# PEER block on one core: eight dense tokens become gathered rows, the v stage turned round and streamed in pairs

## What was changed

Eight of the 256 dense tokens leave both dense streams, whose products then have 248 columns. The 128 slots of each of them are spread over 16 partitions: partition 8 g + t takes the slots 8 g to 8 g + 7 of token t. Eight more gathers of u rows (`mu`) and eight of v rows (`mv`) serve all of them, and one product with a selecting matrix sums the partitions of a token. The indices and weights take this form by way of DRAM (`m_index`, `m_weight`). The v stage is turned round: the tile of v is the stationary operand and HBUF (128x248) the moving one, so the result has channels on partitions and is transposed back at the end. v is loaded as 64 pairs of tiles (1 MB, 8 KB in one piece) through three places; the last four pairs use two of them, as the third takes back the dense residual (`x_kept`). UV has 7 places instead of 8.

```diff
-RING = 8
+RING = 7
 LAG = 44
 MORE = 8
 HB = NB // 2
@@ -36,7 +36,12 @@
 UNIT = 2 * TOPK
 NUNIT = HB * NSLOT // UNIT
 NTOK = 4
-NGRP = HT // NTOK
+XM = 8
+MG = P // XM
+TD = HT - XM
+NGRP = TD // NTOK
+LASTV = 3
...
+        m = q - LATE * UNIT - 4
+        if 0 <= m < 2 * XM and m % 2 == 0:
+            s.append(("mu", m // 2))
+        if m == 2 * XM - 2:
+            s.append(("mH", 0))
+        if m == 2 * XM + 4:
+            s += [("mhg", 0), ("mw", 0)]
+        if 0 <= m - 2 * XM - 8 < XM:
+            s.append(("mv", m - 2 * XM - 8))
...
-        HBUF = BIG[:, :].rearrange("p (j t) -> p j t", t=HT)
+        HBUF = BIG[:, 0:NKEY * TD].rearrange("p (j t) -> p j t", t=TD)
...
+        if j == 6:
+            o += on("my", 0)
+        if j == 8:
+            o += on("my", 1)
...
+        PAIRS = [T8[:, 0, :, :].rearrange("p c n -> p (c n)"), Y[:, HB:NB, :].rearrange("p b n -> p (b n)"),
+                 X[:, HB:NB, :].rearrange("p b n -> p (b n)")]
+        NP = len(PAIRS)
+        LASTX = NKEY // 2 - 5
+
+        def pair_place(m):
+
+            return m % NP if m <= LASTX else (m - LASTX - 1) % 2
+
+        PAIR_PLACE = [pair_place(m) for m in range(NKEY // 2)]
+        PAIR_FILL = [PAIR_PLACE[:m + 1].count(k) for m, k in enumerate(PAIR_PLACE)]
+
+        def v_place(j):
+
+            return PAIRS[PAIR_PLACE[j // 2]][:, j % 2 * DM:(j % 2 + 1) * DM]
+
+        def v_arrived(j):
+
+            return v_in[PAIR_PLACE[j // 2]], 16 * PAIR_FILL[j // 2]
...
+                if j == 46:
+                    sp.wait_ge(mi_ready, 1)
+                    sp.dma_start(m_index, MB[:, :]).then_inc(m_away, 16)
+                    sp.dma_start(m_weight, G[0:XM, HB, :]).then_inc(m_away, 16)
+                if j == 48:
+                    sp.wait_ge(m_away, 32)
+                    sp.dma_start(MIDX[:, :], m_index.rearrange("t (g k) -> g t k", k=XM)).then_inc(m_in, 16)
...
-            v_j = v.rearrange("(i j) n -> j i n", j=NKEY)
-            for j in range(NKEY):
-                if j < NS:
-                    sp.wait_ge(hd_full, NKEY - (NKEY - 1 - j) % NS)
+            v_pair = v.rearrange("(i m j) n -> m i (j n)", j=2, m=NKEY // 2)
+            for m in range(NKEY // 2):
+                k = PAIR_PLACE[m]
+                if m < 2:
+                    sp.wait_ge(hd_full, NKEY - 2 + 2 * m)
+                elif m == 2:
+                    sp.wait_ge(gb_full, NGRP)
+                    sp.wait_ge(x_away, 16)
                 else:
-                    if j == NS:
-                        sp.wait_ge(hd_full, NKEY)
-                        sp.wait_ge(sc_away, 16)
-                        sp.dma_start(SC_BACK[:, 1:4, :].rearrange("p a n -> p (a n)"), away).then_inc(sc_back, 16)
-                    if j == 2 * NS:
-                        sp.wait_ge(gb_full, NGRP)
-                        sp.wait_ge(x_away, 16)
-                        sp.dma_start(X[:, HB:NB, :].rearrange("p b n -> p (b n)"), x_kept).then_inc(x_back, 16)
-                    sp.wait_ge(vd_full, j - NS + 1)
-                sp.dma_start(STREAM[j % NS], v_j[j]).then_inc(v_in[j % NS], 16)
+                    last = max(n for n in range(m) if PAIR_PLACE[n] == k)
+                    sp.wait_ge(vd_full, 2 * last + 2)
+                sp.dma_start(PAIRS[k], v_pair[m]).then_inc(v_in[k], 16)
+                if m == 2:
+                    sp.wait_ge(hd_full, NKEY)
+                    sp.wait_ge(sc_away, 16)
+                    sp.dma_start(SC_BACK[:, 1:4, :].rearrange("p a n -> p (a n)"), away).then_inc(sc_back, 16)
+                if PAIR_PLACE[m] < 2 and m == LASTX + 2:
+                    sp.wait_ge(vd_full, 2 * LASTX + 2)
+                    sp.dma_start(X[:, HB:NB, :].rearrange("p b n -> p (b n)"), x_kept).then_inc(x_back, 16)
...
-                        last = nc.tensor.matmul(PS[(i + 2) % 4][:, 0:HT], ub[:, c, :], T8[:, 1, c, :],
+                        last = nc.tensor.matmul(PS[(i + 2) % 4][:, 0:TD], ub[:, c, :], T8[:, 1, c, XM:HT],
                                                 start=(c == 0), stop=(c == KC - 1))
                     last.then_inc(hd_full, 1)
+                elif step == "my" and i:
+                    pe.wait_ge(my_full, 1)
+                    for c in range(KC):
+                        last = nc.tensor.transpose(PS[5 + c // 4][:, c % 4 * P:(c % 4 + 1) * P],
+                                                   YM[:, c * P:(c + 1) * P], IDENT)
+                        if c % 4 == 3:
+                            last.then_inc(my_full, 1)
                 elif step == "sel":
                     pe.wait_ge(sel_ready, i + 1)
...
-            def v_half(j, t, n):
-                return nc.tensor.matmul(PS[4 + 2 * t + n][:, :], HBUF[:, j, t * P:(t + 1) * P],
-                                        STREAM[j % NS][:, n * HALF:(n + 1) * HALF], start=(j == 0),
-                                        stop=(j == NKEY - 1), skip_group_check=True)
-
-            def v_products(j, t):
-                for n in range(2):
-                    last = v_half(j, t, n)
-                return last
-
-            pe.wait_ge(gm_done, NGRP - 2)
-            pe.wait_ge(gc_done, sum(g < NGRP - 2 for g in COPIED))
-            for j in range(3):
-                pe.wait_ge(v_in[j], 16)
-                v_products(j, 0)
+            def v_chunk(j, c):
+                at = c % 2 * HT
+                return nc.tensor.matmul(PS[4 + c // 2][:, at + XM:at + HT], v_place(j)[:, c * P:(c + 1) * P],
+                                        HBUF[:, j, :], start=(j == 0 and c % 2 == 0), stop=(j == NKEY - 1), skip_group_check=True)
+
+            def back_to_tokens(bank):
+                pe.wait_ge(ot_done, bank + 1)
+                for c in (2 * bank, 2 * bank + 1):
+                    for b in range(HB):
+                        last = nc.tensor.transpose(PS[2 * b + c // 4][:, c % 4 * P:(c % 4 + 1) * P],
+                                                   OT[:, c, b * P:(b + 1) * P], IDENT)
+                last.then_inc(ot_full, 1)
+
             pe.wait_ge(gm_done, NGRP)
             pe.wait_ge(gc_done, len(COPIED))
-            for j in range(3):
-                v_products(j, 1).then_inc(vd_full, 1)
-            pe.wait_ge(ge_done, NKEY)
-            pe.wait_ge(gw_done, len(WEIGHED))
-            for j in range(3, NKEY - 2):
-                pe.wait_ge(v_in[j % NS], 16 * (j // NS + 1))
-                for t in range(HB):
-                    last = v_products(j, t)
+            for j in range(NKEY - LASTV):
+                if j == 3:
+                    pe.wait_ge(ge_done, NKEY)
+                    pe.wait_ge(gw_done, len(WEIGHED))
+                pe.wait_ge(*v_arrived(j))
+                for c in range(KC):
+                    last = v_chunk(j, c)
                 last.then_inc(vd_full, 1)
-            for t in range(HB):
-                for n in range(2):
-                    for j in range(NKEY - 2, NKEY):
-                        if (t, n) == (0, 0):
-                            pe.wait_ge(v_in[j % NS], 16 * (j // NS + 1))
-                        last = v_half(j, t, n)
-                    last.then_inc(acc_full, 1)
+            pe.wait_ge(used, ROWSEQ[("mv", XM - 1)] + 1)
+            for c in range(KC):
+                at = c % 2 * HT
+                nc.tensor.matmul(PS[4 + c // 2][:, at:at + XM], XMA[:, c * P:(c + 1) * P], COLS[:, V_SEL:V_SEL + XM],
+                                 start=False, stop=True, skip_group_check=True)
+            for j in range(NKEY - LASTV, NKEY):
+                pe.wait_ge(*v_arrived(j))
+            for bank in range(4):
+                for c in (2 * bank, 2 * bank + 1):
+                    for j in range(NKEY - LASTV, NKEY):
+                        last = v_chunk(j, c)
+                last.then_inc(acc_full, 1)
+                if bank:
+                    back_to_tokens(bank - 1)
+            back_to_tokens(3)
...
+            for bank in range(4):
+                act.wait_ge(acc_full, bank + 1)
+                nc.scalar.activation(OT[:, 2 * bank:2 * bank + 2, :].rearrange("p c t -> p (c t)"), PS[4 + bank][:, :], ACT.Copy)\
+                    .then_inc(ot_done, 1)
...
+                elif step == "mi":
+                    dve.wait_ge(dense_keys, DENSE[("y", HB * 4 + 3)] + 1)
+                    stt(MB[:, :], ISELS[0:XM, 0, 0, :], float(NKEY), ISELS[0:XM, 0, 1, :], ALU.mult, ALU.add).then_inc(mi_ready, 1)
+                elif step in ("mu", "mv"):
+                    s = ROWSEQ[(step, i)]
+                    k, fill = PLACES[s][0:2]
+                    row = row_place(s)
+                    if (step, i) == ("mu", 0):
+                        dve.wait_ge(ym_done, 2)
+                    dve.wait_ge(row_in[k], 16 * fill)
+                    if step == "mu":
+                        stt(row, row, 1.0, YM[:, :], ALU.mult, ALU.mult, accum_out=MH[:, i:i + 1]).then_inc(used, 1)
+                    elif i == 0:
```

(130 more changed lines are left out.)

## The program it belongs to

```python
def peer_ffn(x, w_q, sub_keys, u, v):             # per block of 128 tokens
    q = (xb @ w_q).reshape(tb, PEER_HEADS, 2, PEER_HALF)
    sc = jnp.einsum('thjd,hjnd->thjn', q, sub_keys)
    s_half, i_half = lax.top_k(sc, K)
    ...
    top_s, top_pos = lax.top_k(cand, K)           # cand: sums of the two halves
    idx = jnp.take_along_axis(cand_idx, top_pos, axis=-1)
    g = jax.nn.softmax(top_s, axis=-1)
    h = jax.nn.gelu(jnp.einsum('td,thkd->thk', xb, u[idx]), approximate=False)
    return jnp.einsum('thk,thkd->td', g * h, v[idx])
```

## Where the time went without the edit

| | |
|---|---|
| profiled execution | 1390.36 us, its span 1388.6 us |
| busy: TensorE, VectorE, ScalarE, GpSimd | 1364.4, 1082.4, 440.1, 647.5 us |
| moved by DMA | 467.69 MB, mean 337 GB/s |
| granted TensorE clock | full in every slice |
| last stretch of the chain of waits | from 945.83 us, 439.52 us of TensorE products of the v stage (L953) |
| a tile of the u stage, from tile to tile | 3.46 us, with a group of gates beside it 4.35 us |
| a load of 512 KB of v, issue to landing | 6.8 us |

### One profiled run, no edit

How to read it: one execution, slowest core, us unless ns; L and a number is a source line. 1 busy time by engine, 2 the same in 40 slices (tenths; PEclk the granted TensorE clock), 3 DMA queues, 4 the chain that set the end, 5 groups by cost and what they waited for, 6 DMA issues and landing times.

```text
span 1388.6 us, 16311 instructions
## 1 busy us (share of the span) xinstructions
PE 1364.4 (98%) x5402; PEld 934.3 (67%) x5402; DVE 1082.4 (78%) x2469; ACT 440.1 (32%) x1219; POOL 647.5 (47%) x516
## 2 busy tenths in 40 slices
PE   7999999999999999999999999999999999999999
PEld 5656648566588888888899999995444444444443
DVE  4535445899899999999998899997977677766655
ACT  2533532444412111112787887881000000000000
POOL 0000000823855443433486756774777666645430
PEclk9999999999999999999999999999999999999999
DMA  8322234975999999988799999999999999999997
GB/s 330 137 108 97 117 143 175 375 291 204 412 412 403 399 336 376 324 316 305 289 409 409 405 399 392 382 390 380 363 410 409 409 409 409 410 409 409 410 409 301
DMA packets 121763, 467.69 MB, mean 337 GB/s; under 512 B 13776, under 2 KB 14160, under 8 KB 115152
## 3 DMA queue, kind: packets, MB, share of 16 engines
q0 software_dynamic: 73728, 268.47, 49.7%
q1 hardware_dynamic: 47664, 197.66, 36.7%
q10 hardware_dynamic: 288, 0.52, 0.1%
HBM read 462.67 MB, written 3.93 MB: 336 GB/s over the span
## 4 chain that ended last, share of the span: by engine, by line
PE 71%; DVE 22%; issue 4%; ACT 1%; DMA 0%; SPq 0%; DVEq 0%; ACTq 0%
PE BANKS L953 32%; PE BANKS L929 15%; PE BANKS L729 11%; DVE X L1623 5%; PE BANKS L721 5%; PE BANKS L948 4%; DVE BIG L1434 2%; DVE BIG L1426 2%; DVE UV L1618 1%; DVE BIG L1618 1%; DVE BIG L1428 1%; DVE SMALL L1431 1%; DVE BIG L1449 1%; DVE SMALL L1423 1%; PE BANKS L701 1%
## 5 line engine op out<-in xcount | busy, mean ns | idle before, releaser
L1665 POOL DMA_INDIRECT UV<-u,IDX x173 | 217.6, 1258 | 376.6 <-DVE IDX L1495 244.4
L1665 POOL DMA_INDIRECT UV<-v,IDX x178 | 232.0, 1303 | 161.3 <-DVE X L1623 107.7
L1623 DVE SCALAR_TENSOR_TENSOR X<-UV,HG,X 128x1024 f32<-128x1024 f32 x178 | 228.4, 1283 | 33.9 <-DMA UV<-v,IDX 31.6
L1618 DVE SCALAR_TENSOR_TENSOR UV<-UV,Y 128x1024 f32<-128x1024 f32 x173 | 210.0, 1222 | 34.5 <-DMA UV<-u,IDX 34.0
L929 PE MATMUL BANKS<-T 128*128 128x256 f32 x1024 | 229.1, 379 | 0.0
L953 PE MATMUL BANKS<-T,BIG 128*128 128x512 f32 x512 | 225.2, 593 | 0.0
L953 PE MATMUL BANKS<-Y,BIG 128*128 128x512 f32 x512 | 225.1, 592 | 0.0
L929 PE MATMUL BANKS<-T,Y 128*128 128x256 f32 x992 | 221.9, 379 | 0.0
L929 PEld LDWEIGHTS BANKS<-T 128*128 128x128 f32 x1024 | 192.3, 190 | 24.5
L929 PEld LDWEIGHTS BANKS<-T,Y 128*128 128x128 f32 x992 | 186.3, 190 | 23.8
L953 PEld LDWEIGHTS BANKS<-Y,BIG 128*128 128x128 f32 x512 | 97.5, 190 | 122.3 <-issue 122.3
(11 more groups left out here) (272 smaller groups left out, 1244.7 us busy)
## 6 DMA issues: line engine op xcount, KB each, us to landing
T<-u_t SPq DMA_DIRECT2D x64, 512.0 KB, 6.7
T<-v SPq DMA_DIRECT2D x64, 512.0 KB, 6.8
Y<-v SPq DMA_DIRECT2D x64, 512.0 KB, 6.8
Y<-u_t SPq DMA_DIRECT2D x62, 512.0 KB, 6.6
BIG<-w_in SPq DMA_DIRECT2D x23, 1024.0 KB, 7.0
BIG<-w_q SPq DMA_DIRECT2D x16, 1024.0 KB, 8.9
BIG<-w_out SPq DMA_DIRECT2D x8, 1024.0 KB, 6.9
UV<-v,IDX POOLq DMA_INDIRECT x178, 9.0
```

What stands on the lines that cost most here:

```text
L1618: stt(row, row, 1.0, Y[:, n // 4, :], ALU.mult, ALU.mult, accum_out=acc).then_inc(used, 1)
L1623: stt(xb, row, HG[:, n % 2, i % UNIT:i % UNIT + 1], xb, ALU.mult, ALU.add).then_inc(used, 1)
L1665: pool.indirect_dma_start(row_place(s), None, u if kind == "ru" else v, bass.IndirectOffsetOnAxis(IDX[:, b, c:c + 1], 0)).then_inc(row_in[ ...
```

## On the chip

The edit cost 0.63% of the run time.

The changed kernel takes 1400.29 us (median of 4 runs, 1398.98 to 1401.15) against 1391.35 us: 1.0063 times as long, with a 95% interval of 1.0046 to 1.0080. It is slower by 8.9 us where 1387.5 us was forecast.

The account below looks back on a forecast made before the run. The gathered-row stream takes over the end from TensorE: 1379.7 + 20.5 - 7.6 - 12 = 1380.6 us. Four additions and a store follow, giving 1385.9 us; 1.5 us less gain makes 1387.5 us, range 1378 to 1397.

Parts of the forecast that it names:

- sixteen more gathered rows (8.4 MB): Row stream: sixteen more gathers of 512 KB add 20.5 us at the 409 GB/s of the saturated stretch.
- Larger pieces of v: v stage transfers: v in packets of 8 KB, at 429 GB/s as in a w_in burst, saves 7.6 us.
- I count 12 of the 13.7 us: u stage: narrower products shorten it by 13.7 us, of which 12 us let the gathered rows pass sooner.
- 351 and 390 GB/s: u stage transfer rates, taken as room for the same rows to pass sooner when that stage gets shorter.
- The stretch behind the u stage: v stage of 434 us: the row stream gains 20.5 us from added gathers and loses 7.6 us through larger packets.
- The 1.5 us taken off for slack that was to vanish: End of kernel: 1.5 us less gain, as transfers have no slack there, moving 1385.9 to 1387.5 us.
- TensorE was to be done near 1366 us: TensorE's end: 13.7 us saved in each of two streams, 3 to 8 us back, so done near 1366 us.
- the columns' 27.4 us: Both dense streams on TensorE: 248 instead of 256 columns save 13.7 us in each.
- 3 to 8 us: TensorE's v stage: transposes and a wait for the first 1 MB of v cost 3 to 8 us.
- The strongest way to a slower end: Transfers and u stage: no gain from 8 KB packets, only 6 us saved against 20.5 added; about 1400 us; slower 0.28.
- Its second half: u stage, in the slower case: VectorE, not TensorE, sets the pace, so only 6 us are saved there.
- Its first half: Transfers, in the slower case: 8 KB packets run no faster than 4 KB ones in the mixture.

## Looking back

### Why the prediction was wrong

The forecast was 1387.5 us, 3.9 us less than before; measured were 8.9 us more. Its frame was right: the end passes from TensorE to the stream of gathered rows, and most of what TensorE saves buys nothing.

- **Main cause of the outcome: sixteen more gathered rows (8.4 MB) on transfers that were already full.** The forecast priced them at 20.5 us, at 409 GB/s. Left out altogether, they gave back 14.0 us (1400.29 to 1386.32 us), and the row stream ended 18.4 us sooner, at 1373.0 us; the rest is not seen in the time because TensorE then sets the end. With all gathers kept and VectorE's operations on the added rows cut to 8 of 1024 columns, the kernel took 1401.1 us, so the price is not VectorE's arithmetic alone. With the operations kept and only the gathers left out, it took 1393.6 us: of 8.4 MB saved, 6.2 MB only left the transfers idle, as places come free in VectorE's order (GpSimd waited 82.9 instead of 48.5 us for VectorE's rows between 682 and 1050 us). An added row costs a transfer and holds a turn, and both had to go to get its price back.
- **Larger pieces of v.** The forecast gave 7.6 us back for loading v in pieces of 8 KB. Loading the same pairs in pieces of 4 KB took 6.1 us more. The size was about right. The rate as a whole rose further, from 409 to 420 GB/s, partly for a reason that no run took apart.
- **The step that failed: "I count 12 of the 13.7 us" for the u stage, the time that narrower products there were to save the row stream.** The stage ended 6.3 us sooner, not 12. Before the first gates VectorE was busy for 264 of 272 us, and the first groups wait for its one-hot operands: TensorE came 4.4 us sooner, waited 5.91 instead of 1.08 us and lost about another 1.5 us at the lower clock. With 256 columns in the u stage the kernel took only 5.8 us more. VectorE's load stood in the forecast as a warning, and the number ignored it. The forecast also read room for the rows out of 351 and 390 GB/s; in the second half of the u stage the transfer engines were already at 1.00 of their capacity with those 390 GB/s, and moved 389 GB/s after the change. This step is 5.7 us of the miss. In the four other profiles with narrow products (rows left out, only their gathers left out, only their operations cut short, pieces of 4 KB) the stage ended at 941.7, 939.5, 941.4 and 940.0 us, so it gained 4.1 to 6.3 us.
- **The stretch behind the u stage was forecast 5.0 us too short.** The forecast had 434 + 20.5 - 7.6 = 446.9 us for the rows, measured were 1391.4 - 939.5 = 451.9 us. It priced the last rows by the transfers alone, 1.28 us for 512 KB at 409 GB/s. VectorE needs 1.39 us from row to row, and its last 16 rows ran without a wait for data. From 1385 us on the transfers moved only 56 GB/s, while VectorE's rows went on to 1391.4 us; in the kernel before, VectorE waited 1.24 us for its last row. That most of the missing 5 us are this backlog is read from the timelines, not from a run of its own. The 1.5 us taken off for slack that was to vanish had no row behind it.
- **TensorE was to be done near 1366 us** and was done at 1379.3 us. It did not set the end here, but it did in the kernel without the added rows, at 1386.3 us. The turned v stage itself runs at 3.35 us a tile, as forecast. With the columns' 27.4 us saved in full it would have been done at 1357.9 us; 21.4 us came back, where 3 to 8 us were estimated. They are 7.4 us of the 13.7 us in the u stage, waits for v of 4.8 us at the start and at the last pairs, 1.7 us at the lower clock after the last wait, 1.8 us of products that add the eight tokens, and for the rest mainly the products and transposes at the end. With all tokens dense and the same v stage the kernel took 1401.9 us, 10.6 us more than the kernel before: the turned stage and the pairs alone are a loss where TensorE sets the end.
- **The strongest way to a slower end,** about 1400 us, gave the right time for half of the right reasons. Its second half happened: VectorE paces the u stage, and about 6 us are saved there. Its first half did not: larger pieces do run faster in the mixture. That the sum still came to 1400 us is luck: it took nothing back for the pieces and had nothing for VectorE's backlog.

### What to carry to other kernels

Where two engines and the transfers all end within a few microseconds of each other, a trade from one to the other gains nothing unless the receiving side has room of its own: here 16 more rows cost 14.0 us, and the change as a whole moved TensorE's end by only 6 us (1385.3 to 1379.3 us), which nothing waited for. Before a shorter product is booked as a gain, look at what the engine beside it delivers at the next meeting point; here an engine at 97% busy gave the gain back there. With two places for 1 MB and one load in flight, TensorE waited at the end of the stream (1.1 and 1.7 us here, 3.2 us with all tokens dense). Whether a supply that stays three deep until the last tile takes these waits away was not tried.

### What the runs showed of the hardware that was not expected

- Gathers of 4 KB pieces mixed with loads in 8 KB pieces moved 420 GB/s; the same loads cut to 4 KB pieces 416 GB/s; the kernel before, with four places of 512 KB, 409 GB/s. The Trainium skill, "DMA: Bandwidth & Descriptors", section "Measured (HBM→SBUF, 128 partitions, SWDGE, issued from GpSimd)", has 425 GB/s for one transfer of 16 MB on one core, and these mixtures come close to it.
- A product with a new stationary operand each time kept its pace down to 248 columns: 3.35 us for 16 of them, 209 ns each, where 16 of 256 columns take 3.46 us; each weight load lasts 190 ns.
- The lower clock came in all profiles of the changed kernel and its variants, behind waits of 1.45 to 7.3 us, and cost 1.5 to 3.1 us each time. At the end of the v stage it came after waits of 1.45, 1.47, 1.51 and 1.66 us that followed 16 products of 8 columns; after the same products and a wait of 1.30 us (gathers of the added rows left out) the clock stayed full. In the profiles of the changed kernel and of the one with all tokens dense it also came near 381 us, ahead of the changed stages: 64 products took 15.74 us after a wait of 2.08 us, where the kernel before and the five others took 14.05 us after the same wait. What decided it there stays open.
